# One layer of a gated-MLP and mLSTM backbone on eight cores: modulation made by rows, the head norm moved to ScalarE, gates of every segment group by group

### What does this kernel compute?

```python
mod_x = silu(c) @ w_ada + b_ada              # (B, 6*D), D = 1024; mod_c the same with c_ctx
sh1, sc1, g1, sh2, sc2, g2 = split(mod_x, 6)
hx = x * (1 + sc1) + sh1
px = hx @ w_in                               # u, v | q, k, value, o | gates
# mLSTM: chunks of 128 tokens, 4 heads, 2 directions; log_f = log_sigmoid(gate + b_f)
b = cumsum(log_f); g = b_last - b + log_i    # weights of the state update, by chunk
C = w_old * C + einsum(exp(g), k, v)
h = h_forward + h_backward                   # per token and head, divided by its denominator
y = head_norm(concat(gmlp, h)) * [1, sigmoid(o)]     # mean and variance over 128 columns
x = layer_norm(ALPHA * x + g1 * (y @ w_out))
x = layer_norm(ALPHA * x + g2 * conv_ffn(x * (1 + sc2) + sh2))
```

### What was edited?

Modulation: the two vectors silu(c) become the stationary operand and w_ada streams past them, 512 columns at a time, into two rows of PSUM; ACT copies the rows to SBUF and PE transposes them back into columns. The small constants are issued by ACT instead of SyncE, the identity ahead of w_ada, and the wait for the constants stands behind the modulation.

Gates: every block is now one group (14 blocks in place of 8). A block's gate matmuls stand at the end of the group before it, its sums, exponents and weights inside its own group.

Loop: DVE's subtraction and product with the o gate are gone. DVE makes -mean*rstd (4 columns), ACT normalises h with it in place (Identity with scale and bias), POOL multiplies by the o gate.

```diff
-BLOCKS = [(0, 0, 1), (1, 0, 1), (2, 0, 1), (2, 1, 1), (2, 2, 1), (2, 3, 1), (3, 0, 4), (4, 0, 4)]
+BLOCKS = [(sl, g, 1) for sl, g in GROUPS[:NG]]
 NB = len(BLOCKS)
...
 B_LAST = [max(n for n in range(NG) if BLOCK_OF[n] == b) for b in range(NB)]
+B_FIRST = [min(n for n in range(NG) if BLOCK_OF[n] == b) for b in range(NB)]
 B_NT = [sum(GT[n] for n in range(NG) if BLOCK_OF[n] == b) for b in range(NB)]
...
         sp.dma_start(out=b_adaT[:], in_=b_ada_d).then_inc(s_cT, 16)
+        sp.dma_start(out=cst[:], in_=cst_d).then_inc(s_cst, 16)
         for blk in range(4):
             sp.dma_start(out=wa[blk], in_=w_ada_d[:, blk * 512:(blk + 1) * 512].rearrange("(k p) n -> p k n", p=128)).then_inc(s_wa[blk], 16)
-        sp.dma_start(out=cst[:], in_=cst_d).then_inc(s_cst, 16)
-        for dst, src in ((flags, flags_d), (bsT, bsT_d), (qkw, qkw_d), (qkb, qkb_d),
-                         (fcw, fcw_d), (fcb, fcb_d), (cwk, cw_d), (xe, xe_d), (ef, ef_d), (gbo, gbo_d.partition_broadcast(128)),
-                         (gbs, gb_d.rearrange("a b -> (a b)").partition_broadcast(128)),
-                         (lng, lng_d.partition_broadcast(128)), (mngT, mngT_d), (ln1c, ln1c_d)):
-            sp.dma_start(out=dst[:], in_=src).then_inc(s_consts, 16)
         def load_group(n):
...
             if i >= 2:
-                sp.wait_ge(s_hn, i - 1)
+                sp.wait_ge(s_y, i - 1)
             sp.dma_start(out=og_in[i % 2], in_=og_d[i]).then_inc(s_ogin[i % 2], 16)
...
         pe.wait_ge(s_siluc, 1)
-        for blk in range(4):
-            b = blk % 2
-            pe.wait_ge(s_wa[blk], 16)
+
+        def ada_T(blk):
+
+            pe.wait_ge(s_modrow, blk + 1)
+            if blk == 0:
+                pe.wait_ge(s_cst, 16)
             if blk >= 2:
...
             for j in range(4):
-                for k in range(8):
-                    mm = pe.matmul(PB[2 + b][:, j * 2:j * 2 + 2], lhsT=wa[blk][:, k, j * 128:(j + 1) * 128], rhs=siluc[:, k, :], start=(k == 0), stop=(k == 7))
+                mm = pe.transpose(PB[2 + blk % 2][:, j * 2:j * 2 + 2], modrow[blk % 2][0:2, j * 128:(j + 1) * 128], ident[0:2, 0:2])
             mm.then_inc(s_adat, 1)
+
+        for blk in range(4):
+            pe.wait_ge(s_wa[blk], 16)
+            if blk >= 2:
+                pe.wait_ge(s_modrow, blk - 1)
+            for k in range(8):
+                mm = pe.matmul(PB[blk % 2][0:2, :], lhsT=siluc[:, k, :], rhs=wa[blk][:, k, :], start=(k == 0), stop=(k == 7))
+            mm.then_inc(s_adaps, 1)
+            if blk:
+                ada_T(blk - 1)
+        ada_T(3)
...
         slot_gates(0)
-        slot_sums(0)
         for n in range(NG):
...
                     v_mm(n, h)
+                if h == 1 and n in B_FIRST:
+                    slot_sums(BLOCK_OF[n])
                 if n and 2 * h < GT[n - 1]:
                     k_T(n - 1, h)
-                if h == 1 and n in B_LAST and n < NG - 1:
+                if h == 3 and n in B_LAST and n < NG - 1:
                     slot_gates(BLOCK_OF[n] + 1)
-                if h == 1 and n == NG - 1:
+                if h == 2 and n == NG - 1:
                     pe.wait_ge(s_win, 256)
...
                     state_mm(n - 1)
-            if n in B_LAST and n < NG - 1:
-                slot_sums(BLOCK_OF[n] + 1)
         gate_sums(0, NT, 8)
...
         act.activation(out=siluc[:], in_=cT[:], func=AF.Sigmoid).then_inc(s_sig, 1)
+        for dst, src in ((flags, flags_d), (bsT, bsT_d), (qkw, qkw_d), (qkb, qkb_d),
+                         (fcw, fcw_d), (fcb, fcb_d), (cwk, cw_d), (xe, xe_d), (ef, ef_d), (gbo, gbo_d.partition_broadcast(128)),
+                         (gbs, gb_d.rearrange("a b -> (a b)").partition_broadcast(128)),
+                         (lng, lng_d.partition_broadcast(128)), (mngT, mngT_d), (ln1c, ln1c_d)):
+            act.dma_start(out=dst[:], in_=src).then_inc(s_consts, 16)
+        for blk in range(4):
+            act.wait_ge(s_adaps, blk + 1)
+            if blk >= 2:
+                act.wait_ge(s_adat, blk - 1)
+            act.activation(out=modrow[blk % 2], in_=PB[blk % 2][0:2, :], func=AF.Copy).then_inc(s_modrow, 1)
         act.wait_ge(s_consts, 16 * 14)
...
         slot_gates(0)
-        slot_weights(0)
         for n in range(NG):
...
                 k_silu(n, h)
-                if h == 2 and n in B_LAST and n < NG - 1:
-                    slot_gates(BLOCK_OF[n] + 1)
+                if h == 2 and n in B_FIRST:
+                    slot_weights(BLOCK_OF[n])
                 if h == 2 and n == NG - 1:
...
             if n in B_LAST and n < NG - 1:
-                slot_weights(BLOCK_OF[n] + 1)
+                slot_gates(BLOCK_OF[n] + 1)
         own_exps()
...
+        def h_norm(c):
+            act.wait_ge(s_hsh, c + 1)
+            for h in range(4):
+                n, t = 4 * (c % 2) + h, Hq[c % 2][:, h * 128:(h + 1) * 128]
+                ins = act.activation(out=t, in_=t, func=AF.Identity, bias=nmh[:, n:n + 1], scale=rstd[:, n:n + 1])
+            ins.then_inc(s_hn, 1)
+
...
         for p in range(NT + 4):
+            if 0 <= p - 1 < NT:
+                h_norm(p - 1)
             if 0 <= p - 2 < NT:
...
                 z_norm(p - 3)
+            if p < NT:
+                h_rstd(p)
             if 0 <= p - 4 < NT:
                 h2T_ev(p - 4, 1)
-            if p < NT:
-                h_rstd(p)
...
         dve.tensor_copy(out=cstb[:], in_=cst[:]).then_inc(s_cstb, 1)
-        dve.wait_ge(s_consts, 16 * 14)
         for blk in range(4):
...
+        dve.wait_ge(s_consts, 16 * 14)
         for lo, hi, vec in ((0, 2, 1), (2, 6, 0)):
...
         slot_gates(0)
-        slot_totals(0)
-        slot_exponent(0)
         for n in range(NG):
...
                     k_weight(n - 1, h)
-                if h == 2 and n in B_LAST and n < NG - 1:
-                    slot_gates(BLOCK_OF[n] + 1)
+                if h == 0 and n in B_FIRST:
+                    slot_totals(BLOCK_OF[n])
+                if h == 1 and n in B_FIRST:
+                    slot_exponent(BLOCK_OF[n])
                 if h == 2 and n == NG - 1:
                     own_gates()
-                if h == 3 and n in B_LAST and n < NG - 1:
-                    slot_totals(BLOCK_OF[n] + 1)
             if n in B_LAST and n < NG - 1:
-                slot_exponent(BLOCK_OF[n] + 1)
+                slot_gates(BLOCK_OF[n] + 1)
         own_chunk_sums()
...
-        def h_center(c):
-
-            dve.wait_ge(s_hmv, c + 1)
-            dve.wait_ge(s_ogin[c % 2], 16 * (c // 2 + 1))
-            for h in range(4):
-                t = Hq[c % 2][:, h * 128:(h + 1) * 128]
-                ins = dve.scalar_tensor_tensor(out=t, in0=t, scalar=mv[:, 4 * (c % 2) + h, 0:1], in1=og_in[c % 2][:, h * 128:(h + 1) * 128], op0=ALU.subtract, op1=ALU.mult)
-            ins.then_inc(s_hn, 1)
+        def h_shift(c):
+            dve.wait_ge(s_hrs, c + 1)
+            if c >= 2:
+                dve.wait_ge(s_hn, c - 1)
+            n = 4 * (c % 2)
+            dve.scalar_tensor_tensor(out=nmh[:, n:n + 4], in0=mv[:, n:n + 4, 0], scalar=-1.0, in1=rstd[:, n:n + 4], op0=ALU.mult, op1=ALU.mult).then_inc(s_hsh, 1)
...
         for p in range(NT + 4):
-            if 0 <= p - 1 < NT:
-                h_center(p - 1)
+            if 0 <= p - 3 < NT:
+                z_sum(p - 3)
             if p < NT:
...
             if 0 <= p - 3 < NT:
-                z_sum(p - 3)
                 z_stats(p - 3)
...
                 masks(p + 1)
+            if p < NT:
+                h_shift(p)
...
-        def scale_h(c):
+        def gate_h(c):
             pool.wait_ge(s_hn, c + 1)
-            pool.wait_ge(s_hrs, c + 1)
+            pool.wait_ge(s_ogin[c % 2], 16 * (c // 2 + 1))
             if c >= 2:
                 pool.wait_ge(s_ytr, c - 1)
-            pool.tensor_tensor(out=yq[c % 2][:, 512:1024].rearrange("p (a b) -> p a b", a=4), in0=Hq[c % 2].rearrange("p (a b) -> p a b", a=4),
-                               in1=rstd[:, 4 * (c % 2):4 * (c % 2) + 4].unsqueeze(2).to_broadcast([128, 4, 128]), op=ALU.mult).then_inc(s_y, 1)
+            pool.tensor_tensor(out=yq[c % 2][:, 512:1024], in0=Hq[c % 2], in1=og_in[c % 2], op=ALU.mult).then_inc(s_y, 1)
...
             if 0 <= p - 1 < NT:
-                scale_h(p - 1)
+                gate_h(p - 1)
             if 0 <= p - 4 < NT:
```

More of the change, by code:

```diff
@@ L199, in build_nc @@
     m3acc = [acc0[:], m3b[:]]
+    modrow = [acc0[0:2, :], m3b[0:2, :]]
     mngT = sb("mngT", [128, 8])
@@ L220, in build_nc @@
     rden = sb("rden", [128, 2, 8])
+    nmh = sb("nmh", [128, 8])
     st1 = sb("st1", [128, 2, 6])
@@ L255, in build_nc @@
     s_siluc = sem("silu_c")
-    s_adat = sem("ada_matmuls")
+    s_adaps = sem("ada_matmuls")
+    s_modrow = sem("modrow_copied")
+    s_adat = sem("modrow_transposed")
     s_mod = sem("mod_written")
@@ L331, in build_nc @@
     s_hrs = sem("headnorm_rstd")
-    s_hn = sem("h_centred_and_gated")
-    s_y = sem("h_scaled")
+    s_hsh = sem("h_shift")
+    s_hn = sem("h_normed")
```

(1 more changed line is left out.)

### What does the profiler show before the change?

One profiled execution on the slowest core, in us unless ns is written; L12 is line 12 of the kernel. 1 busy time (PEld: TensorE's weight loads), 2 busy tenths in 40 slices (PEclk: granted clock), 3 DMA queues, 4 the chain that ended last, 5 costly groups with the idle time before them and its releaser, 6 DMA issues.

```text
span 1320.6 us, 21297 instructions; the slowest of 8 cores (1304.2 to 1320.6 us)
## 1 busy us (share of the span) xinstructions
PE 1102.5 (83%) x6646; PEld 593.9 (45%) x6646; DVE 875.9 (66%) x1939; ACT 595.0 (45%) x1111; POOL 620.7 (47%) x585
## 2 busy tenths in 40 slices
PE   2777899999988988973347777589999999999995
PEld 2775446464543443432234444334444444444442
DVE  0014544757579778786968999647777777756755
ACT  0006565444444544535636666656565656510000
POOL 3026733316027667571303654645555555434554
PEclk9998888999999998985568777889999999999998
DMA  9917991503014143251323574225464464233232
GB/s 198 255 40 218 208 265 65 193 2 128 2 33 142 56 156 103 75 169 55 104 65 117 132 153 132 100 48 65 49 68 53 53 68 49 33 116 128 99 128 80
DMA packets 110319, 138.64 MB, mean 105 GB/s; under 512 B 55296, under 2 KB 62720, under 8 KB 110208
## 3 DMA queue, kind: packets, MB, share of 16 engines
q1 hardware_dynamic: 54704, 114.22, 27.1%
q0 software_dynamic: 55504, 23.06, 15.2%
HBM read 137.24 MB, written 23.07 MB: 121 GB/s over the span
## 4 chain that ended last, share of the span: by engine, by line
PE 57%; DVE 23%; issue 9%; ACT 4%; SPq 4%; POOL 1%; DMA 1%; DVEq 1%; POOLq 0%; ACTq 0%
PE pball L820 22%; PE pball L838 11%; PE pball L566 6%; PE pball L575 5%; PE pball L629 4%; DVE s_arena L1432 3%; PE pball L510 2%; SPq L375 2%; DVE s_arena L1354 2%; PE pball L636 2%; DVE s_arena L1298 1%; DVE s_arena L1296 1%; DVE s_st L1445 1%; DVE s_arena L1440 1%; DVE s_arena L1413 1%
## 5 line engine op out<-in xcount | busy, mean ns | idle before, releaser
L820 PE MATMUL pball<-s_arena 128*128 128x512 bf16 x1344 | 292.6, 381 | 2.0 <-ACT s_arena L1041 2.0
L820 PEld LDWEIGHTS pball<-s_arena 128*128 128x128 bf16 x1344 | 132.0, 98 | 162.4 <-issue 5.5
L1542 POOL TENSOR_SCALAR s_arena<-s_arena,s_mod 128x512 bf16<-128x512 f32 (+1 forms) x144 | 108.8, 774 | 190.0 <-PE pball L575 73.1
L838 PE MATMUL pball<-s_arena 128*128 128x512 bf16 x672 | 145.4, 379 | 0.7 <-DMA s_arena<-w_down 0.7
L1077 ACT ACTIVATE s_xt<-pball,s_fcb,s_fcw 128x512 f32<-128x512 f32 x112 | 87.1, 778 | 82.1 <-PE pball L820 82.1
L629 PE MATMUL pball<-s_arena 128*128 128x512 bf16 x512 | 118.9, 385 | 3.5 <-ACT s_xt L930 3.0
L1483 DVE SCALAR_TENSOR_TENSOR s_xt<-pball,s_fcw,s_xt 128x504 f32<-128x504 f32 x112 | 82.7, 738 | 57.7 <-ACT s_xt L1077 57.7
L778 PE MATMUL pball<-s_arena 128*128 128x512 bf16 x256 | 83.5, 487 | 41.1 <-DVE s_arena L1440 40.7
L1640 POOL TENSOR_TENSOR s_arena<-s_xt 128x512 bf16<-128x512 f32 x56 | 71.3, 1272 | 98.5 <-ACT s_xt L1068 98.5
L566 PE MATMUL pball<-s_arena 128*128 128x512 bf16 (+1 forms) x448 | 114.2, 405 | 0.0
L1173 DVE SCALAR_TENSOR_TENSOR s_arena<-pball,s_cwk,s_arena 128x511 f32<-128x511 f32 (+1 forms) x56 | 39.8, 712 | 101.6 <-ACT s_arena L892 101.1
(11 more groups left out here) (201 smaller groups left out, 2107.7 us busy)
## 6 DMA issues: line engine op xcount, KB each, us to landing
s_arena<-xoT SPq DMA_DIRECT2D x12, 2048.0 KB, 9.9
s_arena<-w_ada SPq DMA_DIRECT2D x64, 256.0 KB, 3.7
s_arena<-w_up POOLq DMA_DIRECT2D x42, 256.0 KB, 4.9
s_arena<-w_ada SPq DMA_DIRECT2D x4, 2048.0 KB, 31.4
s_arena<-xT SPq DMA_DIRECT2D x4, 2048.0 KB, 8.4
s_xt<-x SPq DMA_DIRECT2D x16, 512.0 KB, 4.7
x1s<-s_arena SPq DMA_DIRECT2D x16, 512.0 KB, 2.9
s_arena<-x1s SPq DMA_DIRECT2D x16, 512.0 KB, 3.5
```

The lines of the kernel that those rows point to most:

```text
L820: mm = pe.matmul(PB[2 * (u % 4) + w], lhsT=w_up[fc % NWU][:, w, k, :], rhs=h2T[:, k, g * 512:(g + 1) * 512], start=(k == 0), stop=(k == 7))
L838: mm = pe.matmul(PB[b + hlf], lhsT=gT[fc][:, i * 128:(i + 1) * 128], rhs=w_dn[fc][:, hlf * 512:(hlf + 1) * 512], start=(fc == 0), stop=(fc ...
L1542: ins = pool.tensor_scalar(out=hTs[sl % 2][:, k, g * W:(g + 1) * W], in0=xin[:, k, :], scalar1=mod[:, 8 + k, vec:vec + 1], scalar2=mod[:, ...
```

### What were the times without the change?

| what | value |
|---|---|
| time, median of 3 (range) | 1319.13 us (1317.6 to 1322.02) |
| the profiled execution | 1322.12 us, span 1320.6 us on its slowest core |
| PE, DVE, ACT, POOL busy, share of the span | 83%, 66%, 45%, 47% |
| granted TensorE clock, mean of the slowest core | 0.911 |
| 24 to 86 us: PE busy / granted clock | 54.7 us of 62 / 1.00 |
| 220 to 290 us (segments): PE, DVE, ACT busy of 70 us | 68.97, 43.55, 34.33 |
| 760 to 800 us (loop over chunks): PE, DVE, ACT, POOL busy of 40 us | 30.47, 36.64, 25.66, 20.80 |
| 760 to 800 us: granted clock | 0.79 |

### Did it help?

The edit saved 2.5% of the run time.

The changed kernel takes 1287.48 us (median of 4 runs, 1284.92 to 1288.67) against 1319.34 us before (median of 4): a ratio of 0.9754, 95% interval 0.9732 to 0.9777. It is 31.9 us faster, where 56 were forecast; the forecast was 1263 us in a range of 1240 to 1287 us, and the time lies at the range's upper end, 0.5 us above it. The times given are medians of all executions and the ratios compare only undisturbed ones, since in some executions, whatever the kernel, the cores of one die show a lower granted clock and the time is some per cent longer.

What follows compares the result with a forecast made beforehand. All three changed stages were taken to lie on the path, with ACT replacing DVE as the loop's limit. Gains of 22 (start), 8 (gates) and 26 us (loop) sum to 56, giving 1263 us, 8 times in 10 between 1240 and 1287.

Steps and rivals of the forecast that it cites:

- Loop: Fifteen rounds: removing DVE's product, 4 x 1015 ns per 11.3 us round, makes ACT the limit at 9.3 to 9.6; gains 26 us.
- the allowance for its waits: In the loop, ACT's work makes about 9 us a round, put at 9.3 to 9.6 us with its waits.
- Start: Modulation before the segments: PE follows the DMA of w_ada closely, ending at 60 to 70 us, not 86; gains 22 us.
- Gates: Segment gates: spreading the chain over two groups hides most of PE's 10.1 and 9.0 us waits; six more chains; gains 8 us.
- The forecast's strongest rival: Loop rounds grow to 13 us as ACT awaits DVE's shift; PE's gate-weight wait takes the rest: 1330 us; slower had chance 0.04.

### Why was the prediction right in direction and too large?

The main cause of the measured gain is the loop: VectorE set its pace, and four products per round (subtract the mean, multiply by the o gate) left it. The loop fell from 199.7 to 173.1 us in the mean of the cores, and with the old head norm, product on VectorE, put back in the new order it took 198.7 us again. The main cause of the shortfall is the gates: making them group by group put 14 chains in place of 8, each with four loads of ScalarE's function tables of 1.283 us, and the segments grew from 281.6 to 293.2 us.

- **Loop: forecast 26 us, measured 26.6.** The mechanism was right, and the closeness of the number is in part luck. The price was the product's mean of 1015 ns on the slowest core, four to a round. With the loop's part of the change alone, the rest as before, the loop took 173.3 us; with the product put back it took 198.7. That the limit would pass to ScalarE was right (busy 76.4 of 80 us). Two sizes were off and cancelled. The round after was put at 9.3 to 9.6 us and is 8.75: ScalarE leaves almost no gaps, so the allowance for its waits was too large. The round before was put at 11.3 us, as on the slowest core, but six of the eight cores had 10.33 us. Over the fifteen steps from the first output projection to the last, the mean of the cores fell from 156.9 to 130.1 us, 1.8 us a round; on the core from which the forecast was read the loop fell by 35.2 us, from 207.4 to 172.2.
- **Start: forecast 22 us, measured 17.1.** That PE would follow the DMA was right, and the time per block (7.0 to 9.0 us) was at or below the 9 to 11 put down for it. Off was the arrival of w_ada. The blocks were expected from 24 us to about 50 us; the first came at 27.8 us and PE still waited for the third until 52.2 us. From issue to landing a block took 37.2 us in the median (core 6), against 31.4 before (core 1). That the constants now load at the same time (0.67 MB from another queue, and 256 KB ahead of w_ada) and took part of the DMA's time is the likely reason; at the mean of 222 GB/s up to 70 us they come to about 4 us, an estimate, but no run tried it.
- **Gates: forecast 8 us gained, measured 11.6 us lost.** This is the step that failed. Hiding the chain over two groups did gain 8.5 us: with the new places but the old eight chains the segments took 273.1 us. But six more chains lost 20.1 us. The prediction named them, and ScalarE's work in them, and gave them no price, though the trace before had it: from one group's first eviction of k to the next's it was 14.5 to 15.6 us for the middle groups of the four-group blocks and 20.8 to 23.1 us for groups of the same size with a chain of their own (core 1). With every exponential and logarithm of the chains replaced by the function that k uses anyway, so that no table is loaded, the 14 chains took 253.7 us: with 56 loads (71.8 us of ScalarE) gone the stage was 39.5 us shorter. Some 17 us of that go with a granted clock of 0.95 in place of 0.91 over the stage, which was not tried apart. In two of the fourteen chains another 1.7 us were lost to a small addition of VectorE that took 1.89 us beside GpSimd.
- **The way to a slower kernel.** The forecast's strongest rival, a round of 13 us with ScalarE waiting for VectorE's shift, together with a new wait of PE for the gate weights, did not come out. ScalarE waited for almost nothing (0.2 us between 700 and 780 us), and it was VectorE that waited for rstd, 1.6 us in eight waits. PE's wait for the gate weights did come, at 12 us in two places (7.5 and 4.5).
- **The modulation's gain is not lost again in the segments.** With the old gates and the new modulation and loop, the two cores with a clock of 1.00 and 0.97 in mid-stage took 284.7 and 281.7 us in the segments, as before (281.6), from a start some 15 us earlier. On six cores that run's clock was 0.81 to 0.84 there, and its time, 1286.95 us, is no measure of the gates.

On the table loads, the Trainium skill (ScalarE: Activation LUTs, section "What ACT_TABLE_LOAD costs") states about 1283 ns for the load and a drain of about 1380 ns with it. The trace agrees on the load, 1283 ns in the mean of every group; of the drain it shows nothing, on either side of the load: on core 1 after, a silu ended at 193.61 us, the load began at 193.63, and the exponential behind it started at 194.92.

On the product, the Trainium skill (SBUF — State Buffer, section "SBUF: two separate sides") says that a VectorE instruction with two SBUF inputs and a GpSimd instruction that reads SBUF take one pair of ports in turn, whole instructions at a time. The traces agree: the product took 344 ns in the median and 2469 ns at the longest on core 1 before, beside GpSimd instructions of 2360 and 2480 ns, while VectorE's product of the same size that takes one input from PSUM had a mean of 345 ns.

### What carries over to other kernels?

Before a step is made in more and smaller pieces, count the fixed costs that each piece repeats: here every chain brought four table loads on an engine whose evictions the others wait for in order, and one line that put the old eight blocks back was worth 20 us. A trace often holds the price already, as the difference between a period with the step and one without. And work that leaves the limiting engine is worth what it takes there, collisions with other engines included (4 x 1015 ns on the slowest core here, against a median of 344 ns for a product), up to the load of the engine that takes it over. A forecast read from the slowest core alone holds for that core: here its round was 11.3 us where most cores had 10.3.

### What did the runs show of the hardware that was not expected?

- In one program, the cores differed in the granted clock of the same stretch for no reason that the traces show: with the old gates and the rest of the change it was 0.81 to 0.84 on six cores and 0.97 to 1.00 on two between 220 and 270 us, with PE busy 50.0 of 50 us on five of the six, and the segments some 13 us apart. Cores of one die fell on both sides. The lower value is a steady level of its own, 0.81 in each ten microseconds from 220 to 260 us on core 0, and no mix of 1.2 and 2.4 GHz. In the trace before, the clock there was 0.97 to 0.98 on all cores.
- Small VectorE instructions end together with GpSimd's as well: the addition of the totals, 128 x 16 elements, took 166 ns in the median and 1892 ns at the longest on core 1 after, one of the longest ending 0.02 us behind a run of eight GpSimd instructions that took 6.01 us; and the new shift of four columns took 608 ns on average between 700 and 780 us, against 151 to 164 ns in the first four rounds.
- An fp32 matmul of 512 columns stands in the trace as two records. On core 6 they are 0.43 us apart between 61 and 68 us, at a granted clock of 1.00, where eight matmuls took 7.03 us, and up to 0.85 us apart in the block between 41 and 50 us, at a mean of 0.81.
